# Modulated input by ScalarE from a separately normalised x, square sums by column groups, own columns late, on 8 cores

**Profiler page.** The page is one execution under the profiler, slowest core; times in us unless marked ns, Lnnn a source line. Parts: engine busy times, 40 slices in busy tenths (PEclk is TensorE's granted clock), DMA queues, the critical chain, the costliest instruction groups (busy, mean ns, idle before and its releaser), DMA issues.

```text
span 174.3 us, 3086 instructions; the slowest of 8 cores (171.7 to 174.3 us)
## 1 busy us (share of the span) xinstructions
PE 164.4 (94%) x1197; PEld 119.6 (69%) x1197; DVE 85.9 (49%) x180; ACT 65.9 (38%) x138; POOL 48.9 (28%) x43
## 2 busy tenths in 40 slices
PE   6986989999999999999999999989999999999990
PEld 6951857676667787568899887767777775546660
DVE  0463323754534377998701035894692576015412
ACT  2130251333321338914332253449655332235020
POOL 3002405344134402599943050222232000000001
PEclk9999699999999999999999999999999999999997
DMA  4999999999999993499866194033853999993001
GB/s 104 244 299 305 340 348 319 344 309 348 288 317 338 329 337 141 95 294 281 295 208 192 55 334 128 0 120 125 302 135 111 284 300 287 337 354 126 0 0 62
DMA packets 13566, 39.81 MB, mean 228 GB/s; under 512 B 2032, under 2 KB 2416, under 8 KB 13552
## 3 DMA queue, kind: packets, MB, share of 16 engines
q1 hardware_dynamic: 13408, 39.57, 71.0%
q10 hardware_dynamic: 144, 0.05, 0.1%
HBM read 39.35 MB, written 0.26 MB: 227 GB/s over the span
## 4 chain that ended last, share of the span: by engine, by line
PE 57%; issue 24%; DMA 7%; DVE 5%; SPq 3%; ACT 2%; POOL 1%; POOLq 0%; DVEq 0%; ACTq 0%
PE bank L892 14%; PE bank L894 12%; PE bank L893 12%; DMA raw<-in_ada 7%; PE bank L1008 4%; PE bank L920 4%; PE bank L1051 2%; SPq L286 2%; PE bank L1186 1%; PE bank L930 1%; PE bank L907 1%; PE bank L1205 1%; PE bank L1160 1%; DVE h_lo L622 1%; ACT h_hi L394 1%
## 5 line engine op out<-in xcount | busy, mean ns | idle before, releaser
L338 POOL TENSOR_TENSOR w_lo<-raw,w_hi 128x768 fp32r<-128x768 f32 (+2 forms) x24 | 36.9, 1544 | 53.7 <-ACT w_hi L381 53.6
L892 PE MATMUL bank<-h_hi,w_hi 128*128 128x512 f32 x64 | 26.7, 417 | 0.7 <-DVE h_lo L622 0.6
L894 PE MATMUL bank<-h_hi,w_lo 128*128 128x512 f32 x64 | 25.2, 393 | 0.0
L893 PE MATMUL bank<-h_lo,w_hi 128*128 128x512 f32 x64 | 25.1, 392 | 0.0
L892 PE MATMUL bank<-w_hi,h_hi 128*128 128x264 f32 (+1 forms) x64 | 22.9, 358 | 0.0
L893 PE MATMUL bank<-w_lo,h_hi 128*128 128x264 f32 (+1 forms) x64 | 21.6, 337 | 0.0
L894 PE MATMUL bank<-w_hi,h_lo 128*128 128x264 f32 (+1 forms) x64 | 21.5, 336 | 0.0
L381 ACT ACTIVATE w_hi<-raw 128x768 fp32r<-128x768 f32 (+2 forms) x24 | 16.4, 694 | 7.6 <-DMA raw<-in_w 5.3
L892 PEld LDWEIGHTS bank<-h_hi,w_hi 128*128 128x128 f32 x64 | 12.0, 188 | 5.7 <-issue 4.0
L1008 PE MATMUL bank<-raw,h_own 128*64 128x512 f32 x64 | 15.3, 600 | 0.0
L503 ACT ACTIVATE pT<-bank 128x512 f32<-128x512 f32 x12 | 7.2, 597 | 20.2 <-PE bank L1186 20.2
(11 more groups left out here) (197 smaller groups left out, 245.7 us busy)
## 6 DMA issues: line engine op xcount, KB each, us to landing
raw<-in_ada SPq DMA_DIRECT2D x16, 512.0 KB, 12.8
raw<-in_wq SPq DMA_DIRECT2D x8, 512.0 KB, 12.0
raw<-in_gate SPq DMA_DIRECT2D x8, 512.0 KB, 3.6
raw<-in_wz SPq DMA_DIRECT2D x8, 512.0 KB, 7.3
raw<-in_wo SPq DMA_DIRECT2D x8, 512.0 KB, 9.2
raw<-in_w SPq DMA_DIRECT2D x8, 384.0 KB, 12.1
raw<-in_w2nd SPq DMA_DIRECT2D x8, 260.0 KB, 6.7
raw<-in_fv SPq DMA_DIRECT2D x8, 256.0 KB, 3.7
```

What stands on the lines that cost most here:

```text
L338: pool.tensor_tensor(w_lo[:, s, 0:w], raw[:, UNIT[u] % NRAW, 0:w], w_hi[:, s, 0:w].bitcast(F32), ALU.subtract).then_inc(split_done, 1)
L892: pe.matmul(dst, l_hi, r_hi, start=start, stop=False)
L893: pe.matmul(dst, l_hi, r_lo, start=False, stop=False)
L894: return pe.matmul(dst, l_lo, r_hi, start=False, stop=stop)
```

**Starting point.**

- time, median of 3 runs: 176.46 us (175.92 to 176.56)
- the profiled execution's own time: 177.44 us
- span of its slowest core (2): 174.3 us (cores 171.7 to 174.3)
- granted TensorE clock of the cores, mean: 0.984 to 1.0
- TensorE matmul busy: 164.4 us, 94%
- VectorE, ScalarE, GpSimd busy: 85.9, 65.9, 48.9 us
- read from HBM: 39.35 MB, 227 GB/s over the span

**Task.**

```python
def rms_norm(x, g):
    y = x * lax.rsqrt(jnp.mean(x * x, axis=-1, keepdims=True) + RMS_EPS)
    return y * g

shift, scale, gate = jnp.split(jax.nn.silu(c) @ w_ada + b_ada, 3, axis=-1)
h = rms_norm(x, g_pre) * (1.0 + scale[:, None, :]) + shift[:, None, :]
proj = h @ w_in                      # (512 x 1024) @ (1024 x 4384), float32
...
y = jnp.concatenate([y_fox, y_nsa], axis=-1) @ w_out
return x + gate[:, None, :] * rms_norm(y, g_post)
```

**Patch.** The root of the variance is multiplied into x by VectorE on its own, without the modulation; ScalarE then makes h_hi of it with scale and shift in one operation, and VectorE makes h32 and h_lo with two. The square sums are made in four column groups of 32, without the sum of even and odd chunks on VectorE. The own 64 columns of x come in a transfer of their own behind w6 of chunk 2, issued once the variance is there, and their square, root and modulation lie in steps 3 to 8. Of the constants only the identity comes early, by the queue of ScalarE. For the first two chunks, the six w_hi h_hi products come first, then those of w_lo, then those of h_lo. The fillers are fewer. Lines that declare buffers and semaphores are left out: xT has 512 columns, x_own 64 for each chunk, and the own sums and spread lie in the bank of the columns.

```diff
--- before.py
+++ after.py
...
@@ -283,15 +290,19 @@
         @block.sync
         def _(sp):
             for i, (k0, k1) in enumerate(XPARTS):
-                sp.dma_start(xT[:, k0:k1, :], d["xT"][:, k0:k1, :]).then_inc(x_in[i], 16)
-            sp.dma_start(kon[:, :], d["consts"]).then_inc(kon_in, 16)
+                sp.dma_start(xT[:, k0:k1, :], d["xT"][:, k0:k1, 0:SEQ]).then_inc(x_in[i], 16)
             for n, u in enumerate(UNITS):
                 if n >= NRAW:
                     sp.wait_ge(*released[UNITS[n - NRAW]])
                 kind, i = u
                 w = WIDTH[kind]
                 sp.dma_start(raw[:, n % NRAW, 0:w], d[kind][i]).then_inc(raw_landed[n % NRAW], 16)
+                if u == ("w6", 2):
+
+                    sp.wait_ge(var_done, NT)
+                    sp.dma_start(x_own[:, :, :], d["xT"][:, :, SEQ:XW]).then_inc(xo_in, 16)
                 if u == ("w6", 5):
+                    sp.dma_start(kon[:, P:K_END], d["consts"][:, P:K_END]).then_inc(kon_in, 16)
                     sp.dma_start(cs[:, :, :], d["rope_k"]).then_inc(cs_in, 16)
                     sp.dma_start(csq[:, :, :], d["rope_q"]).then_inc(cs_in, 16)
                 if u == ("w6", 6):
@@ -326,7 +337,9 @@
             pool.memset(vcz[:, :, :], 0.0).then_inc(fills_done, 1)
             pool.memset(hid[:, :, :], 0.0).then_inc(fills_done, 1)
             pool.memset(hsum[:, :], 0.0).then_inc(fills_done, 1)
+
             pool.wait_ge(fills_done, 2)
+            link(pool.tensor_tensor(rstd_col[:, 0:NT], ones[:, 0:NT], mhalf[:, 0:NT], ALU.pow))
             pool.wait_ge(var_done, NT)
             pool.tensor_tensor(rstd_col[:, 0:NT], var[:, 0:NT], mhalf[:, 0:NT], ALU.pow).then_inc(root_done, 1)
 
@@ -343,11 +356,12 @@
                 pool.wait_ge(swapped, 4 * i + 4)
                 pool.tensor_tensor(t_swap[:, i, :], t_swap[:, i, :], cs[:, 1, :], ALU.mult).then_inc(sin_done, 1)
 
-            low(0)
+            for n in range(5):
+                low(n)
             pool.wait_ge(var_done, NT + 1)
             pool.tensor_tensor(rstd_col[0:OWN, NT:NT + 1], var[0:OWN, NT:NT + 1], mhalf[0:OWN, NT:NT + 1], ALU.pow)\
                 .then_inc(root_done, 1)
-            for n in range(1, KD):
+            for n in range(5, KD):
                 low(n)
             sine(T_KC)
             sine(T_KS)
@@ -365,13 +379,14 @@
         @block.scalar
         def _(act):
             act.dma_start(vecT[:, :], d["vec_cols"]).then_inc(cols_in, 16)
+            act.dma_start(ident, d["consts"][:, 0:P]).then_inc(ident_in, 16)
             act.wait_ge(cols_in, 16)
             act.activation(silc[:, 1, :], vecT[:, V_C:V_C + KD], ACT.Tanh, scale=0.5).then_inc(tanhc_done, 1)
             for j in range(KD // 2):
                 act.wait_ge(x_in[XPIECE[2 * j]], 16)
                 if j >= 2:
-                    act.wait_ge(sq_added, j - 1)
-                act.activation(sq_even[:, j % 2, :], xT[:, 2 * j, 0:SEQ], ACT.Square).then_inc(sq_done, 1)
+                    act.wait_ge(sq_summed, 2 * j - 3)
+                act.activation(sq_even[:, j % 2, :], xT[:, 2 * j, :], ACT.Square).then_inc(even_done, 1)
 
             def high(n):
                 u = SPLIT[n]
@@ -381,33 +396,28 @@
                 act.activation(w_hi[:, n % NSPLIT, 0:w], raw[:, UNIT[u] % NRAW, 0:w], ACT.Copy).then_inc(hi_done, 1)
 
             def own_high(c):
-                act.activation(h_own[:, c, :], xT[:, c, SEQ:XW], ACT.Identity, bias=shift[:, c:c + 1])\
+                act.wait_ge(xo_done, 1)
+                act.activation(h_own[:, c, :], x_own[:, c, :], ACT.Identity, bias=shift[:, c:c + 1], scale=amul[:, c:c + 1])\
                    .then_inc(own_done, 1)
 
+            act.wait_ge(xn_done, 1)
+            act.activation(rstd[:, :], RSTD_BANK[:, :], ACT.Copy).then_inc(rstd_done, 1)
             for c in range(KD):
-                if c != 1:
-                    high(c)
-                if c == 1:
+                high(c)
+                act.wait_ge(xn_done, c + 1)
+                act.wait_ge(mod_done, 2 * c + 2)
+                act.activation(h_hi[:, c, :], xT[:, c, :], ACT.Identity, bias=shift[:, c:c + 1], scale=amul[:, c:c + 1])\
+                   .then_inc(h_hi_done, 1)
+                if c == 3:
+                    act.wait_ge(xo_in, 16)
+                    act.activation(sq_odd[:, 0, :].rearrange("p (k t) -> p k t", k=KD), x_own[:, :, :], ACT.Square)\
+                       .then_inc(osq_own, 1)
+                elif c == 5:
                     act.wait_ge(rstd_ready, 2)
-                    act.activation(rstd[:, SEQ:XW], OWN_STAT[:, OWN:2 * OWN], ACT.Copy).then_inc(rstd_done, 1)
-                act.wait_ge(xm_done, c + 1)
-                act.activation(h_hi[:, c, :], xT[:, c, 0:SEQ], ACT.Identity, bias=shift[:, c:c + 1])\
-                   .then_inc(h_hi_done, 1)
-                if c == 0:
-                    act.activation(rstd[:, 0:SEQ], RSTD_BANK[:, :], ACT.Copy).then_inc(rstd_done, 1)
-
-                    act.wait_ge(x_in[XPIECE[KD - 1]], 16)
-                    act.wait_ge(sq_added, 3)
-                    act.activation(sq_even[:, 0, :].rearrange("p (k t) -> p k t", k=KD), xT[:, :, SEQ:XW], ACT.Square)\
-                       .then_inc(osq_own, 1)
-                    high(1)
-                elif c == 1:
-                    act.wait_ge(xo_done, 1)
-                    own_high(0)
-                    act.wait_ge(xo_done, 2)
-                    own_high(1)
-                else:
-                    own_high(c)
+                    act.activation(rstd_own[:, :], OWN_RSTD, ACT.Copy).then_inc(rstd_done, 1)
+                elif c >= 6:
+                    for k in range(4 * (c - 6), 4 * (c - 5)):
+                        own_high(k)
 
             def swap_quarters(i):
                 act.wait_ge(acc_ready, i + 1)
@@ -509,6 +519,9 @@
             for s in range(NI + 1):
                 if s >= 1:
                     pT_copy(s - 1)
+                if s == 1:
+                    act.wait_ge(pcT_ready, 1)
+                    act.activation(pcT[:, :], PT_BANK[:, 0:P], ACT.Copy).then_inc(pcT_copied, 1)
                 if s < NI:
                     act.wait_ge(max_done, s + 1)
                     if s >= 2:
@@ -518,9 +531,6 @@
                                    accum_out=rowsum[:, s:s + 1]).then_inc(exp_done, 1)
                 if 18 + s < len(SPLIT):
                     high(18 + s)
-                if s == 1:
-                    act.wait_ge(pcT_ready, 1)
-                    act.activation(pcT[:, :], PT_BANK[:, 0:P], ACT.Copy).then_inc(pcT_copied, 1)
                 if s == 2:
                     act.wait_ge(ff_abs, 1)
                     act.activation(fe[:, :], fe[:, :], ACT.Exp, scale=-1.0).then_inc(ff_e, 1)
@@ -557,23 +567,19 @@
                 dve.wait_ge(dve_own, link.n)
             link.n = 0
 
+            dve.wait_ge(ident_in, 16)
+            link(dve.tensor_reduce(ident32[:, :], ident.rearrange("p (g t) -> p t g", g=4), AX_X, ALU.add))
             dve.wait_ge(cols_in, 16)
             dve.tensor_scalar(bscale1[:, :], vecT[:, V_BSCALE:V_BSCALE + KD], 1.0, None, ALU.add)
             dve.wait_ge(tanhc_done, 1)
             link(dve.scalar_tensor_tensor(silc[:, 0, :], silc[:, 1, :], 1.0, vecT[:, V_C:V_C + KD], ALU.add, ALU.mult))
             dve.tensor_scalar(silc[:, 0, :], silc[:, 0, :], 0.5, None, ALU.mult).then_inc(silc_done, 1)
             for j in range(KD // 2):
-                o = sq_odd[:, j % 2, :]
                 dve.wait_ge(x_in[XPIECE[2 * j + 1]], 16)
                 if j >= 2:
-                    dve.wait_ge(sq_summed, j - 1)
-                x_odd = xT[:, 2 * j + 1, 0:SEQ]
-                if j == KD // 2 - 1:
-                    dve.tensor_tensor(o, x_odd, x_odd, ALU.mult).then_inc(sq_added, 1)
-                else:
-                    link(dve.tensor_tensor(o, x_odd, x_odd, ALU.mult))
-                    dve.wait_ge(sq_done, j + 1)
-                    dve.tensor_tensor(o, o, sq_even[:, j % 2, :], ALU.add).then_inc(sq_added, 1)
+                    dve.wait_ge(sq_summed, 2 * j - 2)
+                x_odd = xT[:, 2 * j + 1, :]
+                dve.tensor_tensor(sq_odd[:, j % 2, :], x_odd, x_odd, ALU.mult).then_inc(odd_done, 1)
 
             def ada_copy(c):
 
@@ -582,57 +588,53 @@
 
             dve.wait_ge(var_ready, 1)
 
-            dve.wait_ge(kon_in, 16)
             for m in range(NT):
-                dve.tensor_tensor_reduce(out=sq_even[:, 0, m * P:m * P + P], in0=bank[0][:, m * P:m * P + P], in1=ident, scale=1.0 / DM, scalar=EPS,
-                                         op0=ALU.mult, op1=ALU.add, accum_out=var[:, m:m + 1]).then_inc(var_done, 1)
+                dve.tensor_tensor_reduce(out=sq_even[:, 0, 32 * m:32 * m + 32], in0=bank[0][:, 32 * m:32 * m + 32], in1=ident32[:, :],
+                                         scale=1.0 / DM, scalar=EPS, op0=ALU.mult, op1=ALU.add,
+                                         accum_out=var[:, m:m + 1]).then_inc(var_done, 1)
```

(209 more changed lines are left out.)

**Estimate beforehand.** TensorE, busy for 94% of the span, was taken as the bound. Third step 5.1 us earlier, own columns' 1.0 and 0.4 back, pcT 0.5: minus 4.2 us; with 0.6 charged for the clock, 172.9 us, range 170.8 to 175.4.

**Effect.** Change in run time: -0.6%.

| | before | changed |
|---|---|---|
| time, median | 176.26 us (7 runs) | 175.61 us (7 runs) |
| ratio of the undisturbed runs | | 0.994, 95% interval 0.991 to 0.997 |
| the profiled execution's own time | 177.44 us | 174.12 us |
| spans of its cores | 171.7 to 174.3, median 172.9 us | 170.5 to 172.3, median 171.6 us |
| DMA packets, under 512 B | 13,566, 2,032 | 15,135, 3,088 |

A repeat on another chip gave 0.991 (0.987 to 0.995). So the change is a small gain, a quarter of what was forecast. An execution is disturbed, and left out of the ratios, when a whole die lost clock or when it took over 1.5% more than the fastest of its kernel; one changed execution took 196.1 us, with a die that lost clock.

What follows compares the result with a forecast made beforehand.

Steps and rivals of the forecast that it cites:

- the sum: Whole kernel: third step 5.1 us earlier, own columns' sums and spread 1.0 and 0.4 back, pcT 0.5 gained; minus 4.2 us.
- The step read from the wrong core: Start of the first projection product: from 23.2 us to 20.0, with weights landing at 16.7 instead of 17.7.
- The step left out: Behind the first product: longest TensorE wait 0.5 us, so later work was moved forward with no charge for late transfers.
- The term priced too low: Own columns' sums and spread, returning later as TensorE work: a cost of 1.0 and an estimated 0.4 us.
- The term for the clock: Start of the kernel: fewer fillers can put a stretch of low granted clock under products; 0.6 us charged.
- The first two steps: From first product at 20.0 us, no gap: products 8.3, ada groups 3.0, columns and restarts 1.2; third step at 32.5.
- The old third step: Third step before the change: starts near 37.6 us, 34.3 plus one ada group and nine products; 5.1 us gained.
- The copy of pcT: pcT copied earlier in the kernel: a gain of 0.5 us.

**Why the gain was a quarter of the forecast.**

The forecast was 172.9 us, 3.6 us under the kernel before; the changed kernel took 175.6 us against 176.3, ratio 0.994 (0.991 to 0.997), and 175.1 us against 176.7, 0.991 (0.987 to 0.995), on a second chip.

**The main cause: on a typical core the change is worth far less than the sum said, 4.2 us before its charge for the clock.** In the two profiled executions the median core went from 172.9 to 171.6 us, 1.3 us. Of the missing 3 us, 1.2 are a start read from the wrong core, 1.1 a wait that was put at nothing, and 0.5 own columns' work that was priced too low; the rest is 0.1 us of the first steps and rounding. On the second chip, where in the profiled execution TensorE met that wait on two cores only, the median core won 1.7 to 1.8 us.

**The step read from the wrong core.** The forecast took the first product of the kernel before at 23.2 us, from the profile's slowest core, and set 20.0 against it, a gain of 3.2. That core was not typical: its granted clock was 0.5 from 18.5 to 21.9 us, and a core whose weights landed at the same 17.7 us but kept its clock started at 22.5. All eight started at 20.7 to 23.2, median 21.9. The changed kernel's cores start at 18.6 to 20.8, median 19.9. So the arithmetic of the new start was right (19.9 us for the first product and 32.3 for the third step on core 0, the slowest in the profile; 20.0 and 32.5 forecast), and the gain of it was 2.0 us, since the old start was over-read. The execution that was read had itself taken 177.4 us, and the gain was taken off a median of 176.5; the changed kernel's profiled execution, 174.1 us, was its fastest.

**The step left out: what comes earlier meets transfers that do not.** The forecast moved everything behind the eight steps forward as it stood, by the waits of TensorE, which before showed none there. But the DMA queue is full until about 65 us in both kernels (DMA at 9 in every slice but the first up to there), and VectorE has the mask work, which waits for a transfer of 320 KB, selm, ahead of the work that TensorE needs. Before, selm landed at 62.8 us on the slowest core and VectorE came for it at 63.8: a slack of 1.0 us that no list of waits shows (on another core VectorE already stood 1.1 us for it). Changed, VectorE came at 59.3 and selm landed at 64.6 on that kernel's core 0, and six of eight cores lost 1.0 to 1.9 us between the first product of the second keys and values and the transposes of q behind them. On core 0, 0.9 of TensorE's 1.6 us come from the mask work itself, which then ran beside GpSimd and took 1.79 us in place of 0.87. With mask and selm sent ahead of the wq weights selm landed at 54 to 57 us and the loss was gone on every core, in three kernels' profiles of three. On the second chip that won nothing (ratio 0.996 with it against 0.983 without, both with VectorE's wait for the identity moved behind its squares), since few cores waited there and the slowest had lost clock. On a third chip, with the old fillers and that wait moved in the same way, no core fell to half clock at the start, yet the ratio was 0.995: seven of eight cores waited, and the median core took 172.4 us against 173.2. Why the same transfer lands at 62 to 63 us in one execution and at 64 to 66 in another is open. A part may be the own columns' transfer, 256-byte rows: in a kernel with 896 packets fewer selm landed 0.8 us earlier than in another on the same chip, but the two differed in their fillers and their clock too, so this is not shown. The Trainium skill, DMA: Bandwidth & Descriptors, section Why small descriptors are slow (HBM only), has a fixed overhead of about 3 cycles on the 8 of a 256-byte descriptor on trn2; the direction agrees, and no run here isolates it.

**The term priced too low.** The own sums and spread came back as TensorE work: 1.4 us forecast. From the third step to the own gates (the products of wng behind the eight steps) the kernels take 30.9 and 32.8 us, 1.9 more. The matmuls of the sums and the spread take 1.0 and 0.4 of it, as priced, and 0.5 lies between the products around them.

**The term for the clock: right in kind, too small.** The time is that of the slowest of eight cores, and the change made the cores uneven. On the second chip, by means, the median core won 1.7 us and the slowest 0.8; by medians, 1.8 and 0.1. So unevenness took 0.9 us or more, where the forecast charged 0.6. The change cut TensorE's fillers at the start (22, 3 and 6 matmuls to 12, 2 and 4). Where the first squares come late, TensorE now stands still between 6 and 10 us, and on some cores the granted clock then is 0.5 (1.2 GHz) until 12 us or later (to 16.8 us in one variant). Cores with a mean clock under 0.988 went from 3% to 32% there. Executions whose slowest core had lost clock took 175.4 us in the mean, the others 174.0. The kernel before with only its fillers cut in the same way became slower, ratio 1.0049 (1.0023 to 1.0075), with the slowest core up by 1.4 us (173.9 to 175.3) and the median unmoved (173.2): in that kernel the cut of the fillers alone makes the loss. With the old fillers put back into the changed kernel, no core fell ahead of 16 us, in three kernels' profiles of three. But that did not bring the forecast back: with mask and selm sent ahead in both, the ratio was 0.9915 with the old fillers and 0.988 without, and the first products started at 20.6 us in the median against 20.1. Even the executions on the second chip that lost no clock won 2.7 us against the 4.2 of the sum, and 0.9 of the time won there lies outside the spans of the cores.

**The steps that held, or nearly.** The first two steps took 12.4 us, 12.5 forecast. The old third step was put at 37.6 us, where its own terms (34.3 plus 1.0 plus nine times 0.23) and the trace give 37.4, so the two steps gained 1.8 us and not 1.9. The copy of pcT gave its 0.5 us: from q to the end 92.2 to 91.65 us.

**What stays open.** Which late start ends in a low clock and which does not: one changed core stood still from 6.6 to 9.6 us and kept its full clock, another with gaps of 1.0 and 0.6 us lost it. With only the wait for the identity moved behind the squares the ratio was 0.983, and one core of 24 in the three executions behind it had a mean clock under 0.988, but a fourth, left out, took 176.3 us with a core at 0.974; the same with the mask edit, which changes nothing before 40 us, had one such core in every execution. So that 0.983 isn't a measure of its edit. The changed kernel was never run on one chip with and without its old fillers and nothing else changed, and no run had both faults repaired on a chip where both show.

**What to carry to other kernels.**

With one program on all cores, read the place where a change acts on every core before it is priced, and set the median and the slowest apart: a change at the start can speed up most cores and leave the slowest where it was, and a stage read on the slowest core can promise more than the others hold. Work that keeps the clock up is judged by the slowest core over several executions, not by its 0 us on the chain of one core. And when a stage is moved forward, look up the landing time of each transfer that is used behind it and take the slack, since a wait of zero does not say whether the slack is 10 us or 1.

**What was not expected of the hardware.**

- The measured time lies above the span of the slowest core by 1.7 to 1.95 us in all undisturbed executions of the changed kernel and its variants, but by 2.0 to 3.5 us in those of the kernel before (median 2.7 on the second chip), and by 2.0 to 2.1 us in the kernel before with fewer fillers. So of the 1.7 us that the changed kernel won in the mean on the second chip, 0.9 lies outside the spans. No run tells why.
- The same VectorE operation takes nearly four times as long beside GpSimd. The timeline of core 0, changed:

```profile
18.84 1.82 POOL L351 TENSOR_TENSOR w_lo<-raw,w_hi 128x768 fp32r<-128x768 f32 x1 [3.45 <-ACT w_hi L396]
18.90 2.05 DVE L614 TENSOR_SCALAR h<-xT,amul,shift 128x512 f32<-128x512 f32 x1
...
24.56 0.55 DVE L614 TENSOR_SCALAR h<-xT,amul,shift 128x512 f32<-128x512 f32 x1
```

GpSimd begins 0.06 us before VectorE at 18.8 us, and h32 takes 2.05 us, ending 0.3 us behind it; with GpSimd idle at 24.6 us it takes 0.55. It cost nothing there, since TensorE came to h_lo only at 24.2 us. It did cost in the mask work, 1.79 us beside GpSimd's rotation at 64.4 us where the kernel before had 0.87: 0.9 of the 1.6 us that TensorE then waited. The Trainium skill, SBUF — State Buffer, section Who interferes with whom, says that VectorE in a 2-port mode and GpSimd share one port pair and that the second to start is fully blocked, tensor_scalar among the operations; these rows agree, as VectorE was the second to start and ended only behind GpSimd each time.
